# Moving the stationary operands of an expert layer to other addresses by unused space

## The diff under test

Two tiles that nothing reads or writes are declared, one of 448 bytes in front of the region that holds the normalised activations and everything behind it, one of 384 bytes in front of `ht_hi`. All tiles declared behind the first move up by 448 bytes, those behind the second by 832. No instruction changes but in its addresses.

```diff
         token_cols = sb("token_cols", [P, NT, 3])
         spare = sb("spare", [P, 2])
 
+        sb("space1", [P, 112])
+
...
             e_silu = r("e_silu", [P, 512])
             e_h = r("e_h", [P, 512])
 
+            r("space2", [P, 96])
             ht_hi = r("ht_hi", [P, 2, 4, P], F32R)
             ht_lo = r("ht_lo", [P, 2, 4, P], F32R)
```

## The program it belongs to

```python
def swiglu(x, w_gate, w_up, w_down):
    return (jax.nn.silu(x @ w_gate) * (x @ w_up)) @ w_down

def moe_swiglu(x, w_router, w_gate, w_up, w_down):
    logits = (x @ w_router).astype(jnp.float32)
    top_vals, top_idx = lax.top_k(logits, TOP_K)
    gates = jax.nn.softmax(top_vals, axis=-1)
    ...
    for e in range(N_EXPERTS):
        y = y + gate_full[:, e:e + 1] * swiglu(x, w_gate[e], w_up[e], w_down[e])
    return y
```

## The kernel as it stood

| | |
|---|---|
| median of 3 runs | 1450.94 us (1449.02 to 1453.98) |
| the profiled execution | 1455.98 us |
| its span, first to last instruction | 1454.2 us |
| TensorE busy with matmuls | 1425.9 us, 98% of the span |
| VectorE, ScalarE busy | 1143.0 us (79%), 934.7 us (64%) |
| moved by DMA | 425.70 MB, mean 293 GB/s |

### Its profile

The page is one execution under the profiler, slowest core; times in us unless marked ns, Lnnn a source line. Parts: engine busy times, 40 slices in busy tenths (PEclk is TensorE's granted clock), DMA queues, the critical chain, the costliest instruction groups (busy, mean ns, idle before and its releaser), DMA issues.

```text
span 1454.2 us, 21153 instructions
## 1 busy us (share of the span) xinstructions
PE 1425.9 (98%) x7842; PEld 1222.5 (84%) x7842; DVE 1143.0 (79%) x992; ACT 934.7 (64%) x813; POOL 33.8 (2%) x56
## 2 busy tenths in 40 slices
PE   8999999999999999999999999999999999999997
PEld 7899999999897888888788888878888878888886
DVE  7676666667667888888788888878888887888886
ACT  5554333335557777777677777767777776777775
POOL 3000000000010000000000000000000000000000
PEclk9999999999999999999999999999999999999999
DMA  9335544444316999999899999889999988999993
GB/s 364 132 117 183 189 176 174 173 175 146 119 59 256 356 365 360 378 378 350 310 358 371 361 376 373 339 313 376 365 367 366 370 337 317 361 367 371 366 370 123
DMA packets 61349, 425.70 MB, mean 293 GB/s; under 512 B 7360, under 2 KB 7360, under 8 KB 10816
## 3 DMA queue, kind: packets, MB, share of 16 engines
q1 hardware_dynamic: 59968, 419.59, 76.5%
q0 software_dynamic: 1280, 4.72, 1.4%
HBM read 418.51 MB, written 5.77 MB: 292 GB/s over the span
## 4 chain that ended last, share of the span: by engine, by line
PE 92%; DVE 4%; ACT 2%; issue 1%; DMA 0%; SPq 0%; DVEq 0%; ACTq 0%
PE bank L514 29%; PE bank L516 28%; PE bank L515 28%; PE bank L907 2%; ACT w_hi L964 1%; DVE w_lo L1298 1%; PE bank L838 1%; PE bank L693 1%; PE bank L676 1%; PE bank L665 0%; DMA raw<-w_mix 0%; DVE xn_lo L1304 0%; PE bank L845 0%; ACT prob L1005 0%; PE bank L783 0%
## 5 line engine op out<-in xcount | busy, mean ns | idle before, releaser
L1298 DVE TENSOR_TENSOR w_lo<-raw,w_hi 128x2048 fp32r<-128x2048 f32 x394 | 898.1, 2290 | 217.3 <-ACT w_hi L964 215.7
L964 ACT ACTIVATE w_hi<-raw 128x2048 fp32r<-128x2048 f32 x394 | 753.1, 1914 | 172.3 <-PE bank L516 171.6
L514 PE MATMUL bank<-w_hi,xg_hi 128*128 128x512 f32 x896 | 362.0, 404 | 9.5 <-issue 8.0
L515 PE MATMUL bank<-w_lo,xg_hi 128*128 128x512 f32 x896 | 356.5, 398 | 0.0
L516 PE MATMUL bank<-w_hi,xg_lo 128*128 128x512 f32 x896 | 356.2, 398 | 0.0
L514 PEld LDWEIGHTS bank<-w_hi,xg_hi 128*128 128x128 f32 x896 | 169.9, 190 | 49.9 <-issue 9.2
L516 PEld LDWEIGHTS bank<-w_hi,xg_lo 128*128 128x128 f32 x896 | 169.8, 189 | 41.3
L515 PEld LDWEIGHTS bank<-w_lo,xg_hi 128*128 128x128 f32 x896 | 170.1, 190 | 38.3
L514 PE MATMUL bank<-xn_hi,w_hi 128*128 128x272 f32 (+1 forms) x608 | 178.8, 294 | 1.3 <-DVE w_lo L1482 0.8
L514 PE MATMUL bank<-w_hi,ht_hi 128*128 128x512 f32 x448 | 177.5, 396 | 0.0
L516 PE MATMUL bank<-xn_hi,w_lo 128*128 128x272 f32 (+1 forms) x608 | 175.9, 289 | 0.0
(11 more groups left out here) (201 smaller groups left out, 1202.7 us busy)
## 6 DMA issues: line engine op xcount, KB each, us to landing
raw<-w_moe SPq DMA_DIRECT2D x336, 1024.0 KB, 7.2
raw<-w_ffn SPq DMA_DIRECT2D x42, 1024.0 KB, 4.7
raw<-w_mix SPq DMA_DIRECT2D x16, 1024.0 KB, 4.9
h_t<-x_t SPq DMA_DIRECT2D x4, 272.0 KB, 4.9
raw<-w_mix SPq DMA_DIRECT2D x4, 256.0 KB, 5.4
raw<-w_mix SPq DMA_DIRECT2D x2, 512.0 KB, 7.6
acc<-h_tok POOLq DMA_DIRECT2D x1, 1024.0 KB, 11.1
h_tok<-acc SPq DMA_DIRECT2D x1, 1024.0 KB, 8.5
```

The source lines that it names most:

```text
L514: pe.matmul(o, a_hi, b_hi, start=start, stop=False)
L515: pe.matmul(o, a_hi, b_lo, start=False, stop=False)
L964: act.activation(w_hi[:, g % SPLIT, :], raw[:, g % RAW, :], ACT.Copy).then_inc(hi_ready, 1)
L1298: dve.tensor_tensor(w_lo[:, g % SPLIT, :], raw[:, g % RAW, :], w_hi[:, g % SPLIT, :].bitcast(F32), ALU.subtract).then_inc(lo_ready, 1)
```

## Timing with the edit

The kernel now needs 0.98% less time.

The changed kernel takes 1436.37 us (median of 4 runs, 1433.61 to 1439.57) against 1450.47 (4 runs): ratio 0.9902, 95% interval 0.9881 to 0.9924. A second measurement with six runs against eleven gave 1436.18 against 1452.10: 0.9888, interval 0.9870 to 0.9906. The forecast was 1433.6 us, 0.988 of the time before.

The account below looks back on a forecast made before the run. TensorE's matmul pace with xg and ht stationary was taken to bound the kernel. Gains of 15.3 + 2.0 = 17.3 us gave 1438.7 us profiled, 1433.6 us against the median 1450.94; range 1420 to 1458.

Parts of the forecast that it names:

- What bounds the kernel: Whole kernel: the pace of TensorE's 4,032 matmuls with xg or ht stationary sets the time, 935 us, 64% of the span.
- Gathered tokens, 227.6 ns and 15.3 us: Expert matmuls with xg stationary, start 448 to 384: 2,688 steps go from 233.3 to 227.6 ns, 15.3 us gained.
- The lower end: Matmuls with xg stationary: smallest excess in the trace, the gather's 9.7 ns, gives 223.0 ns a step, 27.7 us gained.
- The scatter is the telling one: Scatter at the end: pick_t shares xg's stationary start 448 and its pace, 234 ns, so the stationary start matters.
- Turned activations, 2.0 us: Expert matmuls with ht stationary, start 64 to 384: 1,344 steps go from 229.1 to 227.6 ns, 2.0 us gained.
- The dense layers at nothing: Dense layers: streamed xn, mix and ff pass through all eight starts before and after alike; no change in time.
- What could be late next: VectorE's split of the weights: usual slack 0.58 us, used up only at 24 ns a step; split limiting 0.03.
- the forecast's term: Whole kernel: summed gain of 17.3 us, from 15.3 with the gathered tokens and 2.0 with the turned activations.
- no effect of the address: Rival: the address does not matter to a weight load, xg and ht differ otherwise; 1450.9 us, chance 0.20.
- the last quarter: Rival: starts in a 512-byte stretch's last quarter are slow; ht rises to 233.3 ns, 5.6 us lost, 1456.6 us; slower 0.17.
- The tiles landed where the sizes said: Rival: rounding of sizes keeps the moved tiles from landing at 384; given no chance.
- From the forecast to the median: Whole kernel: 1438.7 us for the profiled execution, 1433.6 us in terms of the runs' median 1450.94, 1.2% less.

Follow-up runs that it names:

- the moved weights: Against the changed kernel, the streamed weights w_hi and w_lo start at 192 instead of 128, with xg and ht still at 384; 1442.66 us.
- the second space alone: Against the kernel before, only the unused tile in front of ht_hi: ht goes from 64 to 448, xg stays at 448; 1457.75 us.

## Afterwards

### Why the prediction came out, and where it failed

- *What bounds the kernel*: held. Steps of TensorE with xg and ht set the time, and their paces carried the gain, 18.6 us.
- *Gathered tokens, 227.6 ns and 15.3 us*: measured 226.8 in the stretch, 15.7 us in the account. The size was right, the reason was not, so the hit is luck. I took the dense layer as the nearest row because 384 and 128 are both multiples of 128. The start 0 is one too and has 232.6 and 233.0 ns. What is common to 384 and the streamed 128 is a distance that is a multiple of 256, and I had not considered distance at all. The value came from the middle of two rows, one over all distances and one at 192; either row alone, 226.1 or 229.1 ns, would have missed by some 4 us. The lower end, 223.0 ns from the gather's 256 columns, was reached by no stretch of 512 columns here: the lowest has 226, the scatter's five steps, then 226.6.
- *"The scatter is the telling one"*: misread. It shares its start with xg but not its distance: 448 less 64 is 384, 128 past a multiple of 256, where xg's distance was 64. Both are dear (232.6 to 234 and 233 ns). After the change pick_t and y lie at the same start, distance 0, and it takes 226 ns.
- *Turned activations, 2.0 us*: 2.9 us measured, and by the distance too, not by the reason given.
- *The dense layers at nothing*: held, 126.0 ns, and for the reason given: the slices run through all distances, so any shift by 64 only changes their order, as the pattern of steps under the moved weights shows. It was true for shifts by 64 alone; by 32 there is 0.8 ns a step to gain.
- *What could be late next*: failed. I put the point at 24 ns a step from one slack of 0.58 us, called usual. At the step from xg to ht some slacks are smaller, and 1.3 us of new waits came at 6 ns a step. In sum 18.6 us of pace less 1.3 is 17.3, exactly the forecast's term: two small errors offset each other, which is luck again.
- *The rivals*: no effect of the address, and the last quarter, are both refuted by ht, which gained at 384. "No effect" also fails with the second space alone, which took ht to 233.5 ns. The tiles landed where the sizes said. The Trainium skill's rule in "SBUF — State Buffer", "Who interferes with whom", by which the weight loads' port and the stream's are independent, does not fit this trace as the prediction applied it: two operands of one engine cost each other up to 7.5 ns a step by where they start (226.8 against 234.3 ns).
- *From the forecast to the median*: 16 us in the longer measurement, 14 in the first. The steps at half the clock vary from 7 to 29 between executions of kernels with the full pauses, 1.4 to 5.6 us, and blur a difference of this size.

Why a distance of 0 is cheap with 512 columns and not with 272, and odd multiples of 32 dear with 512 columns but cheap in the dense layers, no run here shows.

### What to carry to other kernels

Where matmuls follow each other without a pause, compare the time from one start to the next with the columns divided by the clock, for each stationary tile separately. If the excess differs between tiles with the same streamed operand, try the address of the stationary tile relative to the streamed one: a few hundred bytes of unused space moved this kernel by 1%. Scan the distances instead of carrying over the best one, as it differs between 512 and 272 columns here. And move both operands in turn: an argument from one tile's own address looked convincing here and was wrong.

### What the runs showed that was not expected

- The step of a 512-column matmul of these products depends on the distance between the starts of its two operands past a multiple of 256 bytes: 227 ns at 0, 229 at 192, 233 to 234 at the other six distances tried in steps of 32.
- The dense layers, 272 columns with slices 64 bytes further each, had 125.2 ns on the mean at distances that are odd multiples of 32 and 126.1 at multiples of 64, the other way round than the experts. Within the latter the three steps on a slice take 374 to 382 ns by its distance.
- A pause of 2.4 to 3.3 us from start to start at a pair's end was followed by none to 13 steps at half the clock, mostly 6 to 8 where there were any; five filling matmuls took all of them away and 2.7 us off the median, within runs that overlap.
